# One hybrid decoder layer on 8 cores: sixteen weight slabs read from a bf16 copy in DRAM

### Which function is being tuned?

```python
h = rmsnorm(x, norm_w)
u_pool, z_pool, z_ssd, xbc, dt, q, z_att, gates = split(h @ w_in)
y_pool = pool_mixer(u_pool) * silu(z_pool)              # windows 2, 4, 8, 16, per-group linear
xs, B, C = split(silu(causal_conv(xbc)))
y_ssd  = rmsnorm((ssd_scan(xs, dt, A, B, C, h0) + D * xs) * silu(z_ssd), ssd_norm_w)
y_att  = attention(q, mem_k, mem_v) * silu(z_att)       # 256 memory tokens, 4 heads
g = sigmoid(gates)
merged = g[0] * (y_pool @ w_pool_out) + g[1] * (y_ssd @ w_ssd_out) + g[2] * (y_att @ w_att_out)
y = rmsnorm(x + merged @ w_out, final_norm_w)
```

### What does the change do?

The sixteen slabs from G00 to O1 get a bf16 copy in DRAM, `wb_d`. In tile 0, slot s casts slab 22 + s from `wcat_d` into row block s of it by one DMA from GpSimd (`cast_slab`), after waiting for the cast of two slots before. Every load of these slabs, in all tiles and the tail, reads the copy; it waits for the slab's cast, which from tile 1 on is a wait already passed.

```diff
+    wb_d = TT(nc.dram_tensor("wb", [16 * 128, 4096], BF16, kind="Internal"), 4096)
...
             else:
-                e.dma(slabs[n % NSLAB].a(0), wcat_d.a(index * 128 * 4096, [1, 4096])).then_inc(*mark("slab%d_in" % (n % NSLAB), *key, by=16))
+                src, row = wcat_d, index
+                if key[0] != "M" and SLABS.index(key[0]) >= 18 and key[1] >= 0:
+                    src, row = wb_d, SLABS.index(key[0]) - 18
+                    e.wait_ge(*at("wb%d_out" % (row % 2), row))
+                e.dma(slabs[n % NSLAB].a(0), src.a(row * 128 * 4096, [1, 4096])).then_inc(*mark("slab%d_in" % (n % NSLAB), *key, by=16))
             loaded[0] = n + 1
+
+    def cast_slab(e, row):
+
+        if row >= 2:
+            e.wait_ge(*at("wb%d_out" % (row % 2), row - 2))
+        e.dma(wb_d.a(row * 128 * 4096, [1, 4096]), wcat_d.a((22 + row) * 128 * 4096, [1, 4096])).then_inc(*mark("wb%d_out" % (row % 2), row, by=16))
...
         if s < 15:
             pool_hsd(e, t, s + 1)
+        if t == 0:
+            cast_slab(e, s)
         if j == 0:
```

### Where does the old version spend its time?

One profiled execution on the slowest core, in us unless ns is written; L12 is line 12 of the kernel. 1 busy time (PEld: TensorE's weight loads), 2 busy tenths in 40 slices (PEclk: granted clock), 3 DMA queues, 4 the chain that ended last, 5 costly groups with the idle time before them and its releaser, 6 DMA issues.

```text
span 2058.3 us, 32221 instructions; the slowest of 8 cores (2027.0 to 2058.3 us)
## 1 busy us (share of the span) xinstructions
PE 1488.9 (72%) x9873; PEld 787.8 (38%) x10050; DVE 1017.0 (49%) x1647; ACT 865.5 (42%) x1665; POOL 541.2 (26%) x736
## 2 busy tenths in 40 slices
PE   0569899585667888567667878937576888966685
PEld 0325555342323444343233444424332444434443
DVE  1517666373456687213125778513246677633233
ACT  1425665242135666332024666523324656532321
POOL 5102233221412244210001334423211324532311
PEclk9869999897888999888788999979888999988997
DMA  8463544576346444498985344697864444488886
GB/s 163 96 131 74 108 103 96 142 133 141 77 109 123 83 86 95 118 160 142 177 172 123 64 83 83 105 215 173 194 140 116 85 95 83 93 184 185 193 166 163
DMA packets 128997, 261.00 MB, mean 127 GB/s; under 512 B 14384, under 2 KB 87408, under 8 KB 110128
## 3 DMA queue, kind: packets, MB, share of 16 engines
q0 software_dynamic: 31552, 170.47, 47.4%
q1 hardware_dynamic: 97280, 88.47, 14.3%
HBM read 391.17 MB, written 38.24 MB: 209 GB/s over the span
## 4 chain that ended last, share of the span: by engine, by line
PE 37%; DMA 27%; DVE 13%; issue 11%; ACT 6%; SPq 3%; POOL 1%; DVEq 1%; ACTq 0%; another core or an unknown queue 0%; POOLq 0%
PE psb L102 30%; DMA ssm_s<-s_h0n 8%; DMA slab<-wcat 4%; DVE cacc L130 4%; PE psb L101 4%; PE psb L105 3%; SPq L152 3%; DMA slab<-cv 3%; DMA s_h0n<-sts 2%; DMA slab<-ck 2%; DVE t L120 2%; DMA A_bc<-alog 1%; ACT E L117 1%; DMA mk_p<-kvf 1%; DMA syd<-s_yd 1%
## 5 line engine op out<-in xcount | busy, mean ns | idle before, releaser
L102 PE MATMUL psb<-hT,slab 128*128 128x512 bf16 x2490 | 607.1, 393 | 49.7 <-DVE CBm L120 12.9
L102 PEld LDWEIGHTS psb<-hT,slab 128*128 128x128 bf16 x2560 | 251.5, 101 | 351.2 <-issue 97.0
L130 DVE SCALAR_TENSOR_TENSOR cacc<-cext,cwT,cacc 128x512 f32<-128x512 f32 x288 | 230.2, 809 | 30.3 <-POOL cext L133 8.1
L120 POOL TENSOR_TENSOR xdd<-xdt,ecd 128x512 bf16<-128x512 bf16 x64 | 69.1, 1080 | 380.7 <-DVE xdt L120 254.8
L152 POOL DMA_DIRECT2D slab<-wcat x146 | 82.5, 566 | 327.1 <-PE psb L102 271.6
L102 PE MATMUL psb<-slab,hT 128*128 128x512 bf16 x500 | 127.0, 402 | 32.5 <-DMA slab<-wcat 21.3
L130 DVE SCALAR_TENSOR_TENSOR MT<-E,CBm 128x512 bf16<-128x512 f32 x128 | 104.9, 830 | 92.2 <-ACT E L117 90.6
L117 ACT ACTIVATE gt<-psb 128x512 f32<-128x512 f32 x96 | 56.2, 596 | 222.5 <-PE psb L102 222.5
L102 PE MATMUL psb<-ysT,slab 128*128 128x512 bf16 x497 | 123.7, 407 | 12.7 <-DMA slab<-wcat 11.6
L120 DVE TENSOR_TENSOR s_h0n<-s_h0n,psb 128x512 f32<-128x512 f32 x64 | 43.0, 684 | 165.6 <-POOL s_h0n L120 104.8
L120 POOL TENSOR_TENSOR s_h0n<-s_h0n,s_cdg 128x512 f32<-128x512 f32 x64 | 67.7, 1065 | 151.2 <-ACT s_h0b L117 151.2
(11 more groups left out here) (312 smaller groups left out, 2754.7 us busy)
## 6 DMA issues: line engine op xcount, KB each, us to landing
slab<-wcat POOLq DMA_DIRECT2D x146, 1024.0 KB, 11.1
s_h0n<-sts SPq DMA_DIRECT2D x64, 256.0 KB, 5.7
ssm_s<-s_h0n SPq DMA_DIRECT2D x64, 256.0 KB, 6.2
xt<-xp SPq DMA_DIRECT2D x24, 512.0 KB, 9.2
slab<-ck POOLq DMA_DIRECT2D x8, 1024.0 KB, 15.5
slab<-cv POOLq DMA_DIRECT2D x8, 1024.0 KB, 17.2
spx<-stg SPq DMA_DIRECT2D x18, 256.0 KB, 3.3
xr<-xp SPq DMA_DIRECT2D x8, 512.0 KB, 13.2
```

The lines of the kernel that those rows point to most:

```text
L102: return self.e.matmul(out, lhsT=lhsT, rhs=rhs, start=start, stop=stop)
L120: return Dry() if self.e is None else self.e.tensor_tensor(out=out, in0=in0, in1=in1, op=op)
L130: return Dry() if self.e is None else self.e.scalar_tensor_tensor(out=out, in0=in0, scalar=scalar, in1=in1, op0=op0, op1=op1)
```

### How fast was the old version?

| | before |
|---|---|
| three runs, median | 2061.8 us |
| the profiled execution | 2059.82 us |
| its span (slowest core, core 0) | 2058.3 us |
| spans of the other cores | 2027.0 to 2052.7 us |
| TensorE (PE) busy | 1488.9 us, 72% |
| VectorE (DVE), ScalarE (ACT), GpSimd (POOL) busy | 1017.0, 865.5, 541.2 us |
| software queue, share of 16 DMA engines | 47.4% (170.47 MB written) |
| hardware queue | 14.3% (88.47 MB) |
| HBM read, written | 391.17 MB, 38.24 MB |

### Faster or slower?

Run time went down by 2.8%.

| | before | after |
|---|---|---|
| median of the runs compared | 2062.5 us | 2002.3 us |
| lowest to highest | 2056.5 to 2079.0 | 1999.3 to 2009.3 |
| ratio, 95% interval | | 0.9723, 0.969 to 0.9756 |
| span of the profiled execution | 2058.3 us (core 0) | 1997.8 us (core 2) |

The kernel is 60 us faster: less than the 100 forecast, inside the range of 1915 to 2025. To see where the time went, the span is cut at the first TensorE weight load of each stage (of the pooled rows' product for a merge, of the output slab's for a seam, of the normalized rows' transposition for tile 0). Each number is the median over the eight cores, in us; "slots" holds the seam too.

What follows compares the result with a forecast made beforehand. The prediction took transfers to limit the merges of tiles 1 to 3 and TensorE tile 0's slots. Its terms, -35 - 30 - 26 - 7 - 7 + 5 = -100 us against 2059.8, gave 1960 us, range 1915 to 2025.

Steps and rivals of the forecast that it cites:

- load of a copied slab: A 1 MB bf16 slab load was to take 2.9 us of all engines, against 5.6 for a casting load.
- tile 1's merge: In tile 1's merge, 13 of 15 weight loads get lighter by 2.7 us each: 35 us off, bounds 15 to 50.
- tile 2's merge: In tile 2's merge, state transfers queued among slab loads speed up with half the slab traffic: 30 us off.
- tile 3's merge: In tile 3's merge, all 15 weight loads change, but less shows as TensorE is busier: 26 us off.
- tile 0's merge: Tile 0's merge, at 60% DMA and waiting for many small transfers, gets lighter loads: 7 us off.
- tail: In the tail, the last of four slab loads was to land some 7 us sooner, bounds 3 to 10.
- the casts in tile 0's slots: Sixteen casts of 6 us were to fit the DMA engines' free time in tile 0's slots; 5 us charged.
- One sign of the mechanism: State landings in the merges of tiles 2 and 3 should come down towards 4 us.
- The 26 us of slack: In tile 0's slots, a slab load delayed 6 us by a cast was covered by 26 us before its first product.
- rival 2: Rings of states and slabs pace the merges once transfers are lighter, each term about a third: 2027 us, chance 0.11.
- Rival 1: Slab loads cost by what they write, so no merge shortens and only the casts' 5 us are added: 2065 us, chance 0.05.
- Rival 3: Casts above 6.7 us fill tile 0's slots, each further microsecond costing 16 us; 2088 us at 15 us each, chance 0.04.

Runs made afterwards that it cites:

- the smaller packets: The changed kernel with each cast moved as 128 rows of 8 KB instead of 32 pieces of 32 KB: 1985.9 us, tile 0's slots 370.2 us.
- the run with the casts alone: The changed kernel with the sixteen casts kept in tile 0's slots, but every load reading the f32 slabs: 2109.5 us, ratio 1.0279 against before.

### Why was the prediction right and where it was wrong?

| step | forecast | bounds | measured |
|---|---|---|---|
| load of a copied slab, us of all engines | 2.9 | 2.5 to 3.5 | 3.1 |
| a cast, the same | 6 | 5.6 to 10.8 | 5.7 alone, 7.3 among loads |
| tile 1's merge | -35 | 15 to 50 off | -28 |
| tile 2's merge | -30 | 5 to 45 off | -27 |
| tile 3's merge | -26 | 5 to 40 off | -22 |
| tile 0's merge | -7 | 0 to 15 off | +2; -6 with spaced casts |
| tail | -7 | 3 to 10 off | -10 |
| **the casts in tile 0's slots** | **+5** | **0 to 20** | **+41** |

What bounds the kernel was read rightly: the merges of tiles 1 to 3 were limited by transfers, and lighter loads shortened them, each by a little less than forecast. In tile 1's merge the software queue's time was to fall by 36 us, from 166 to 130, both read over 190 of its 231 us; over the whole merge it fell by 37, from 185 to 148, of which 28 showed in the stage. One sign of the mechanism missed: states land after 5.1 us in tile 2 (5.3 before) and 6.6 in tile 3 (5.7 before), not near 4. The 32 pieces pass in less time all the same, and ScalarE's wait for them in tile 2 fell by 35 us; why their landing did not is open.

The step that failed is the charge for the casts, 5 us, with a bound of 20, where the runs show 41. Three parts of it were wrong. First, "16 x 6 = 96 us fit beside the 47% of 203 us in use (107 us are free)" takes a cast at its lone price, where it is right (5.7). Among the slab loads, one a slot, a cast takes 7.3 us (6.1 and 7.0 in every second slot, in the two runs), and sixteen of those are 117 us, more than the 107. Second, free time averaged over the stretch is not free where the casts stand: with one cast a slot, and slab loads in the same slots, 28 us of work is issued in 21. Eight casts in tile 0, half of that work, cost nothing in every second slot and 23 us in consecutive ones. Whether sixteen could be free in one tile was not tested; one a slot is the widest spacing that sixteen slots allow. Third, the prediction named the place, ScalarE's wait for the sample's writes, but bounded it by the 6.1 us of a trace that had no such backlog; on the core shown seven late landings became 51.7 us of stops. The 26 us of slack that were to cover a slab load were read at one load only, and another, at 177.22, came to stand in the chain.

The gain stood up without the price: with eight casts in each of two tiles the kernel is 104 us faster than before (2057.9 to 1954.2), where the forecast's terms without the casts add up to 105. That the result lies inside the range owes something to luck. The upper end of 2025 was set to reach up to rival 2, not for a price of the casts, and 2002 is nearer to rival 2's 2027 than to 1960. By the stages it is not rival 2: its merges were to give -12, -10 and -8.

Rival 1, that a load is paid by what it writes, is out: 1 MB written takes 5.6 us of the engines cast and 3.1 copied. The Trainium skill's 6.15 us for a 1 MB load (DMA: Bandwidth & Descriptors, Bandwidth) is above the copied load's 5.1 us from issue to landing too. Rival 2, the merges' own dependences, fits what is left of tile 3's merge, whose chain is now TensorE's, but only after 22 of the 26 us had come off. Rival 3's condition, casts above 6.7 us each, was met among the loads (7.3 us; 8.2 in tile 1), though not by a lone cast. Its sign, GpSimd's wait on a cast, does not show in tile 0's slots of after; it does with the casts in tile 1, 19.2 us. Its price does not fit: at 16 us for each microsecond above 6.7 it gives some 10 us, not 41, as the sample's writes pay before GpSimd does.

The stage medians lose 52 us together and the slowest core 60; core 0 of before lay 6 us above its next neighbour. Put with the measured +41 in place of +5, the forecast's own sum is -64.

Left open: by what path the smaller packets took 11 of the 41 us, why a cast takes 7.3 us among loads and 5.7 alone, and why a 256 KB write on the hardware queue gets so small a share of the engines once the software queue is full.

### What carries over to other kernels?

Free time of a shared resource is to be read where the added work stands and between its neighbours, not as a mean over the stage, and a transfer's price is to be taken in company, not alone: sixteen casts that were to fit into 107 free us cost 41 with one in every slot, and nothing with eight in every second slot of two tiles. When a stop appeared, a second buffer for the one stream that stopped handed it to the next; spacing the added transfers, over more tiles as the copy is needed late, removed it. And a one-time cost that pays back in every later pass is best tested by itself first: the run with the casts alone gave +49 us for them and some -107 for the reads, and so told which half to mend.

### What did the runs show of the hardware?

A lone cast from DRAM to DRAM takes the same time on the 16 engines as a lone cast into SBUF, 5.7 and 5.6 us for 2 MB read, and a copy that reads 1 MB takes 3.1: the time goes with the bytes read (that the cast itself has a part in it is not ruled out). Among slab loads one a slot the cast took 7.3 us, in tile 1, with the software queue at 98.7%, 8.2. Writes on the hardware queue fare badly beside a full software queue: 256 KB that land in 2.5 us when little else runs took up to 20.9 us, and 16 KB behind such a write stood in the chain for 38. In the slots where this made TensorE wait, its mean granted clock fell from 1.00 (163:366 before), the 2.4 GHz level throughout, to 0.92 (170:400 after), some of it at 1.2 GHz. That is little of the 41 us: over all of tile 0's slots the recorded matmuls took 143 ns each (277.4 us for 1935, 58:420), 142 before (264.5 us for 1861, 58:379).
